# Products of the sample tile in 32-row column groups, maxima by transposes, and an even split of turned blocks

**Profiler page.** The page is one execution under the profiler, slowest core; times in us unless marked ns, Lnnn a source line. Parts: engine busy times, 40 slices in busy tenths (PEclk is TensorE's granted clock), DMA queues, the critical chain, the costliest instruction groups (busy, mean ns, idle before and its releaser), DMA issues. The chain is left out here.

```text
span 1272.0 us, 18311 instructions
## 1 busy us (share of the span) xinstructions
PE 1154.5 (91%) x5987; PEld 640.2 (50%) x5988; DVE 667.1 (52%) x1894; ACT 494.5 (39%) x911; POOL 405.4 (32%) x456
## 2 busy tenths in 40 slices
PE   6999999999999799889899899998389999999980
PEld 4645655555555477656686545555333333333320
DVE  5506578999991277267747622226712332233238
ACT  4425357556311222044525511113054444444427
POOL 0010001102898631188208164421113332332220
PEclk9997889999999789599999899998589999999995
DMA  9401000011111100130000154326038789886456
GB/s 354 170 20 33 1 1 1 1 33 34 34 33 36 51 2 5 29 138 2 2 1 2 41 210 164 145 91 258 39 102 255 237 290 297 256 272 222 82 149 214
DMA packets 36769, 136.96 MB, mean 108 GB/s; under 512 B 9626, under 2 KB 13258, under 8 KB 31834
## 3 DMA queue, kind: packets, MB, share of 16 engines
q1 hardware_dynamic: 29210, 108.79, 23.4%
q0 software_dynamic: 7488, 27.27, 9.1%
HBM read 101.24 MB, written 34.80 MB: 107 GB/s over the span
## 5 line engine op out<-in xcount | busy, mean ns | idle before, releaser
L524 PE MATMUL p<-hT,p_wfm 128*128 128x512 f32 (+1 forms) x576 | 188.7, 490 | 0.0
L2387 PE MATMUL p_G<-p_wgu,p_xT 128*64 x416 | 184.8, 597 | 0.5 <-ACT p_xT L2312 0.5
L2389 PE MATMUL p_G<-p_high_gu,p_xT 128*64 128x512 f32 x416 | 184.8, 597 | 0.0
L524 PEld LDWEIGHTS p<-hT,p_wfm 128*128 128x128 f32 x576 | 96.7, 190 | 92.8 <-issue 92.5
L2208 POOL DMA_INDIRECT sum_rows<-p_ys,p_dest_of x26 | 55.7, 2144 | 197.5 <-DVE p_ys L2249 197.5
L2322 ACT COPY p_high_gu<-p_wgu 128x1024 f32 x104 | 101.0, 1042 | 39.4 <-issue 36.7
L2387 PEld LDWEIGHTS p_G<-p_wgu,p_xT 128*64 128x64 f32 x416 | 55.0, 137 | 109.4 <-issue 109.4
L807 DVE TENSOR_SCALAR_CACHE_REDUCE key_bias<-p_score,p_trial 128x272 bf16<-128x272 f32 (+4 forms) x155 | 108.4, 759 | 1.1
L534 PE MATMUL p<-p_wtm,hT 128*128 128x399 f32 x288 | 106.4, 530 | 0.0
L2411 PE MATMUL p_Y<-p_wd,p_heT 128*64 x208 | 93.5, 592 | 3.3 <-DVE p_high_d L2265 3.3
L2413 PE MATMUL p_Y<-p_high_d,p_heT 128*64 128x512 f32 x208 | 93.6, 592 | 0.0
(11 more groups left out here) (475 smaller groups left out, 2144.0 us busy)
## 6 DMA issues: line engine op xcount, KB each, us to landing
p_wgu<-in_w_gu SPq DMA_DIRECT2D x16, 2048.0 KB, 9.4
p_wd<-in_w_down SPq DMA_DIRECT2D x16, 1024.0 KB, 13.1
p_wfm<-in_w_fm SPq DMA_DIRECT2D x13, 512.0 KB, 4.1
p_x<-in_x SPq DMA_DIRECT2D x9, 512.0 KB, 12.1
h_rows<-p_x SPq DMA_DIRECT2D x9, 512.0 KB, 12.4
p_h<-h_rows SPq DMA_DIRECT2D x9, 512.0 KB, 3.3
h_rows<-p_h SPq DMA_DIRECT2D x9, 512.0 KB, 2.6
sum_rows<-p_h SPq DMA_DIRECT2D x9, 512.0 KB, 4.0
```

The source lines that it names most:

```text
L524: mm = nc.tensor.matmul(ps[3 * u + c][:, 0:b - a], w[:, u, k, :], m.hT[:, k, a:b], start=k == 0, stop=k == KD - 1)
L2387: nc.tensor.matmul(pG[u][low, :], xT[:, u, k, low], wgu[:, ds(slot, 1), k, :].rearrange("p a n -> p (a n)"), start=k == 0, stop=k == KD - 1)
L2389: mm = nc.tensor.matmul(pG[u][high, :], xT[:, u, k, high], high_gu[:, u, k, :], start=k == 0, stop=k == KD - 1)
```

**Starting point.**

- median of 3 runs: 1270.09 us (1269.67 to 1273.88)
- profiled execution: 1273.79 us, its span 1272.0 us
- TensorE (PE) busy: 1154.5 us, 91% of the span
- VectorE (DVE) busy: 667.1 us, 52%
- ScalarE (ACT) busy: 494.5 us, 39%
- granted TensorE clock, mean of the span: 0.928
- granted clock by slices of 31.8 us: 9 (full) in most, 5 in the slice from 509 to 541 us
- VectorE idle before the mask (L1582) until the last of the sample's logits (L1659): 10.2 us

**Reference program.**

```python
# GLA, mLSTM: products of each stream's queries with its carried state
o   = einsum('bhts,bshv->bthv', att, v) + einsum('bthd,bhdv->bthv', q * exp(b), S0)
num = einsum('btsh,bshv->bthv', qk, v) + sp[..., None] * einsum('bhvd,bthd->bthv', C0, q)
# DSA: index scores and logits against each stream's cached keys
raw    = einsum('bthi,bsi->bths', qi, ki_all)
iscore = einsum('bth,bths->bts', wi, relu(raw))
logits = einsum('btkgd,btnkd->btkgn', q, k_sel) * DH_C ** -0.5
```

**Change tried.**

- The sample's products take 32 columns of the stationary operand (the rows of two streams) rather than 128, and write those 32 rows of PSUM. The even streams come first, one in each of four column groups, and open the sums; the odd ones follow and close them. This holds for the index scores, the GLA and mLSTM states and the DSA logits.
- The maxima of the mLSTM rows are spread by a transpose of the broadcast column rather than by a matmul with the identity.
- The turned blocks of a head are split evenly over its banks: 9 blocks as 3, 3, 3 rather than 4, 4, 1; 6 as 3, 3; 5 as 3, 2. A bank that holds the block of 16 meta tokens together with others is turned and copied with 128 rows.

```diff
@@ -124,6 +124,14 @@
         self.o = at + (n + 31) // 32 * 32
         assert self.o <= self.end, (self.tag, name, self.o - self.end)
         return self.m.at(self.tag + name, shape, at, dtype)
+
+
+def pair_rows(i):
+
+    return slice(2 * SLEN * (i // 2), 2 * SLEN * (i // 2) + 2 * SLEN)
+
+
+EVEN_ODD = [i for odd in range(2) for i in range(odd, NSEQ, 2)]
 
 
 def over(ap, shape):
...
@@ -625,9 +633,9 @@
                             if t < NT:
                                 mm = nc.tensor.matmul(out[:, 0:b - a], m.fm[i_rows(h), F_QI, q_cols(t)], m.fm[i_rows(h), F_KI, a:b])
                             else:
-                                for j in range(NSEQ):
-                                    nc.tensor.matmul(out[:, 0:P], qiz[i_rows(h), j, :], kiC[i_rows(h), j, :],
-                                                     start=j == 0, stop=j == NSEQ - 1)
+                                for j in EVEN_ODD:
+                                    nc.tensor.matmul(out[pair_rows(j), 0:P], qiz[i_rows(h), j, pair_rows(j)], kiC[i_rows(h), j, :],
+                                                     start=j % 2 == 0, stop=j % 2 == 1)
                                 mm = nc.tensor.matmul(out[:, P:SK], m.fm[i_rows(h), F_QI, q_cols(t)],
                                                       m.fm[i_rows(h), F_KI, PROMPT:ALL])
                             mm.then_inc(raw_ready, 1)
...
@@ -1308,8 +1316,9 @@
                         pe.wait_ge(s0_in, 16)
                         pe.wait_ge(attm_ready, t + 1)
                         for h in range(HA):
-                            for i in range(NSEQ):
-                                T.matmul(gO(h), gqz[g_rows(h), i, :], S0[g_rows(h), i, :], start=i == 0, stop=False, skip_group_check=True)
+                            for i in EVEN_ODD:
+                                T.matmul(bk[pair_rows(i), 1, DVA * h:DVA * h + DVA], gqz[g_rows(h), i, pair_rows(i)], S0[g_rows(h), i, :],
+                                         start=i % 2 == 0, stop=False, skip_group_check=True)
                             mm = T.matmul(gO(h), attm[:, t % 2, h, :], v_a(t, h), start=False, stop=True, skip_group_check=True)
                             if h < HA - 1:
                                 own.link(mm)
...
@@ -1333,7 +1342,7 @@
                     if t:
                         pe.wait_ge(diff_ready, t)
                     for p, e in every_two:
-                        mm = T.matmul(pM[:, 2 * e + p, :], over(M[:, slot(t), 2 * p + e:2 * p + e + 1], [P, P]), ident)
+                        mm = T.transpose(pM[:, 2 * e + p, :], over(M[:, slot(t), 2 * p + e:2 * p + e + 1], [P, P]), ident)
                     mm.then_inc(max_ready, 1)
                     if t:
                         pe.wait_ge(tot_ready, t)
...
@@ -1359,10 +1368,10 @@
                         pe.wait_ge(c0_in, 16)
                         pe.wait_ge(mqz_ready, 1)
                         for p in range(2):
-                            for i in range(NSEQ):
+                            for i in EVEN_ODD:
                                 for e in range(2):
-                                    mm = T.matmul(mI(e, p), mqz[m_rows(e), p, i, :], C0[m_rows(e), p, i, :], start=i == 0, stop=i == NSEQ - 1,
-                                                  skip_group_check=True)
+                                    mm = T.matmul(bk[pair_rows(i), 3 + e, 256 + VE * p:256 + VE * p + VE], mqz[m_rows(e), p, i, pair_rows(i)],
+                                                  C0[m_rows(e), p, i, :], start=i % 2 == 0, stop=i % 2 == 1, skip_group_check=True)
                     mm.then_inc(m_inter, 1)
                     pe.wait_ge(kw_ready, t + 2)
                     if t < NT:
...
@@ -1466,6 +1475,11 @@
 
             return [(META + P * j, P) for j in range(t + 1)] + [(0, META)] if t < NT else [(0, P), (P, P)]
         n_groups = lambda t: -(-len(blocks(t)) // 4)
+
+        def group(t, k):
+
+            size = -(-len(blocks(t)) // n_groups(t))
+            return size * k, blocks(t)[size * k:size * k + size]
         copied_to = [sum(n_groups(t) for t, h in heads[0:2 * p:2]) for p in range(NP + 1)]
         groups_to = [sum(n_groups(t) for t, h in heads[:g]) for g in range(len(heads) + 1)]
 
...
@@ -1557,9 +1570,9 @@
                     for k in range(n_groups(t)):
                         n = groups_to[g] + k
                         dve.wait_ge(turned, n + 1)
-                        part = bl[4 * k:4 * k + 4]
+                        first, part = group(t, k)
                         rows = max(x[1] for x in part)
-                        nc.vector.tensor_copy(pT[p % 2][0:rows, 4 * k:4 * k + len(part), 1, :],
+                        nc.vector.tensor_copy(pT[p % 2][0:rows, first:first + len(part), 1, :],
                                               pP[n % 2][0:rows, 0:len(part), :]).then_inc(second_copied, 1)
 
                 n_masked = 0
...
@@ -1653,22 +1665,21 @@
                             if t < NT:
                                 mm = nc.tensor.matmul(bank[:, 0:b - a], q, m.fm[rows, F_CK, a:b])
                             else:
-                                for c in range(NSEQ):
-                                    nc.tensor.matmul(bank[:, 0:P], qz[rows, j, c, :], kC[rows, c, :],
-                                                     start=c == 0, stop=c == NSEQ - 1)
+                                for c in EVEN_ODD:
+                                    nc.tensor.matmul(bank[pair_rows(c), 0:P], qz[rows, j, c, pair_rows(c)], kC[rows, c, :],
+                                                     start=c % 2 == 0, stop=c % 2 == 1)
                                 mm = nc.tensor.matmul(bank[:, P:SK], q, m.fm[rows, F_CK, PROMPT:ALL])
                             mm.then_inc(logit_ready, 1)
 
                 def turn(g):
                     t, h = heads[g]
-                    bl = blocks(t)
                     pe.wait_ge(exp_ready, g + 1)
                     for k in range(n_groups(t)):
                         n = groups_to[g] + k
                         if n >= 2:
                             of = max(x for x in range(g + 1) if groups_to[x] <= n - 2)
                             pe.wait_ge((first_copied, second_copied)[of % 2], copied_to[of // 2] + n - 2 - groups_to[of] + 1)
-                        part = bl[4 * k:4 * k + 4]
+                        first, part = group(t, k)
                         rows = max(x[1] for x in part)
                         for j, (a, _) in enumerate(part):
                             mm = nc.tensor.transpose(pP[n % 2][0:rows, j, :], logit[:, g % 4, a:a + rows], cols(m, "ident"))
```

More of the change, by code:

```diff
@@ L1621, in copies @@
                         act.wait_ge(turned, n + 1)
-                        part = bl[4 * k:4 * k + 4]
+                        first, part = group(t, k)
                         rows = max(x[1] for x in part)
-                        nc.scalar.copy(pT[p % 2][0:rows, 4 * k:4 * k + len(part), 0, :],
+                        nc.scalar.copy(pT[p % 2][0:rows, first:first + len(part), 0, :],
                                        pP[n % 2][0:rows, 0:len(part), :]).then_inc(first_copied, 1)
```

**Outcome.** The edit saved 2.4% of the run time.

| | before | after |
|---|---|---|
| median of the runs compared | 1269.88 us (4 runs) | 1240.40 us (4 runs, 1237.68 to 1242.38) |
| ratio, 95% interval | | 0.9763 [0.9742, 0.9784] |
| span of the profiled execution | 1272.0 us | 1238.4 us |
| mean granted TensorE clock of it | 0.928 | 0.935 |

What follows compares the result with a forecast made beforehand. TensorE was taken to set the pace where the change acts, 91% busy in the span. Savings of 6 + 7 + 8 + 4 + 3 + 1 = 29 us gave near 1,241 us; expected 1,243 us, range 1,234 to 1,256.

Steps and rivals of the forecast that it cites:

- That four groups share the array: Sample tile's products: 32-row products in four column groups run side by side, 28 to 64 ns a pass as bounds.
- The end of the recurrent phase: Sample's GLA and mLSTM products with cached states: 7 to 9 and 3 to 5 us saved, wholly on the path.
- The indexer: Sample's 32 small score products before the projections, 9.7 us for 64 passes: 6 to 8 us saved, 6 summed.
- The attention: Sample's 128 passes, 14.9 us: 7 to 11 us saved, 7 counted because VectorE then becomes the limit.
- The maxima: mLSTM maxima, two passes to one transpose, 36 times: 6 us of TensorE, 3 counted as VectorE is nearly as late.
- The even split: Turned blocks: same columns moved, a few waits for a bank shortened, 1 us saved.
- The way to the other side: Attention's sample stretch: granted clock falls to half, some 30 us more, 1,275 us; slower was given 0.02.

**Why the prediction was right.**

The forecast was 1,243 us within 1,234 to 1,256; the sum behind it came to 29 us, near 1,241. Measured were 1240.4 us, 29.5 us less than before.

The main cause: the sample tile's products with its caches and states are cut to 32 rows of output, so that four column groups of TensorE (32 of its 128 columns each) work at once. With this part alone the kernel took 1240.8 us, 0.9768 of before, where the whole change took 1240.4 us, 0.9763 of before. With two groups of 64 rows in place of four the kernel took 1245.9 us, and a head's 16 passes in the attention took 1.09 us; with four groups they take 0.64 us, at full width 1.86 us (14.9 us for 128).

**That four groups share the array, read from products that were already in the kernel: right.** The forecast took 28 to 64 ns a pass as bounds. 16 passes in 0.64 us, of which the last takes 0.27, are 25 ns from start to start (0.37 us over 15), just under the lower bound; four start within about 20 ns of each other, and the next four 109 ns after them. The traces have the whole scale, in ns per column of a pass: 0.85 for products of 128 columns of the array (512 columns in 435 ns), 0.43 for two groups (444 ns for a pair of passes of 512), 0.29 for three groups of only 16 columns (399 columns in 117 ns) and 0.22 for four of 32 (292 columns in 64 ns). The 16-column products are narrower than the 32-column ones and slower, since only three groups work: the number of groups counts, not the width. The Trainium skill says in "TensorEngine Tiling (Array Packing)", Tiling Modes, that different tiles of the array load weights and multiply in parallel; the trace agrees, with 0.85 against 0.22 ns a column.

**The end of the recurrent phase: 12 us forecast, 16.7 measured, a term that was too small.** From the sample's first GLA product to the first logits the two traces show 31.5 and 14.9 us (32.5 and 33.1 in two other traces with wide products, 14.6 to 15.9 in the others with four groups). The two groups of products lost 9.6 and 6.2 us instead of 8 and 4. That is because the forecast priced the new passes by the bounds for 128 to 292 columns, 28 to 64 ns, where these stream 64 or 65 columns and take some 14 ns (64 passes in 0.9 us). At full width the GLA passes had not been shorter for their 64 columns: 16 of them took 1.99 us at full clock, passes of 128 columns in the attention 1.86. For GLA narrowing is thus worth a factor of eight and not four; why the wide ones take that long was not tested. The forecast also left out the clock: the wide products ran for 4.3 us at full clock in the first trace, then at a granted 0.50 to the end of the phase. Put at full clock, the products alone would have lasted about 7 us less (an estimate: two heads of GLA at 1.99 instead of 3.67 us, and half of mLSTM's 7.1). The narrow ones meet little of it. That narrowing is what shortens the low clock there fits the traces, three with wide products and five with narrow ones, but no run shows it by itself.

**The indexer: 6 us forecast, 3.4 or about 6.3 measured, by where the low clock lies.** The forecast took 9.7 us, the busy time of the sample's scores, as their price, but more than half of it ran at the low clock in that trace. In a trace of the same wide products that, like the changed kernel's, met the scores at full clock (only the maxima were altered there) the stretch from the first of them to the work behind the last took 8.13 us, against 4.80 in the changed kernel; from the index scores to the end of the projections these two took 309.9 and 306.5 us. In two other traces with narrow products the low clock came at the same places as in the trace before, the last time for a shorter stretch, and they took 311.8 and 311.5 us there, against 318.0. So of the 11.5 us between the traces before and after, about 8 belong to the low-clock stretches of one execution. Which of the two gains the timed runs have is not shown.

**The attention: 7 us forecast, 7.6 measured; the size was right and the reason wrong.** The sample's pairs took 26.1 us before and 18.5 with the products alone. The products themselves lost 9.8 us of busy time; some 2 us of it were given back where the array goes between 32-column and 128-column products (below). The forecast had counted 7 of 7 to 11 us because VectorE would become the limit there. It does not: TensorE's timeline shows no wait for it in the sample's pairs, only 0.4 to 0.6 us at a time for ScalarE's copies. That the two agree is luck.

**The maxima: 3 us forecast, none measured.** This step failed. The kernel before with transposes alone took 1.0004 of its time [0.9986, 1.0022]. The forecast saw that VectorE was nearly as late, and still counted half. The transposes end 0.5 us earlier, TensorE then waits 0.40 us for VectorE's totals, and the tile's period stays at 7.18 us.

**The even split: 1 us forecast, about 2 measured** (0.9982 [0.9961, 1.0003] by itself), so not clearly different from either 1 us or none in time. A pair of the longest tile waits once for a bank instead of three times, 0.3 us less, and tiles 7 to 4 of the attention took 101.5 to 103.4 us in the five traces with the split, 105.0 to 105.1 in the three without.

Sum: 16.7 + 3.4 + 7.6 + 0 + 2 = 29.7 us, or 32.6 with the larger gain in the indexer, against 29.5 measured and 29 summed in the forecast. That the total came so close is in part luck: one term was too small, one came to nothing, one was right for a wrong reason. The way to the other side, a granted clock of 0.50 through the attention's sample stretch, did not come: from 610 to 640 us it was 1.00 in the changed kernel.

**What to carry to other kernels.**

Where several small products write disjoint rows of one tile through zero-padded operands of full width, cut the stationary operand to the 32 rows that count: with 128 columns streamed, two groups about halved the time of a pass and four quartered it; in the GLA products, of 64 columns, four made it an eighth, since the wide ones had taken as long as passes of 128. The order of issue did not matter here. Price such a change from products of that shape that the kernel already has, at the number of columns that will stream and at the clock of that stretch. Before shortening one engine's step in a loop, look at which engine releases the next step: 0.5 us less on TensorE was worth nothing where VectorE came hardly earlier than it was needed.

**What the runs showed of the hardware.**

- The groups need no alternating issue: with pairs of neighbours in the same 32 rows 128 passes took 5.3 us against 5.1, and the kernel 1239.7 us.
- Going between shapes costs. In the attention a head's 16 narrow passes and the two wide ones behind them start 0.99 us apart (615.73 and 616.72 us in the trace after), where 16 passes of 25 ns and two of 128 columns at 0.85 ns would make 0.62: 0.37 us a head for the two switches, an estimate from these rows. The Trainium skill says in "TensorEngine Tiling (Array Packing)", Key Properties, that a change of the tiling mode drains TensorE, that is, has it run empty first; these 0.37 us agree with it.
- The low-clock stretches lie elsewhere from one kernel to the next. In the kernel before, 0.50 was granted from 430 to 450 us and again from 510 to 530; after, from 420 to 450, and 0.83 in each 10 us from 500 to 530; in the kernel with the products in the order of the streams it was granted from 430 to 440 and then 0.57 and 0.58 from 450 to 470. The recurrent prompt tiles took 68.1 to 74.2 us accordingly. What decides it stays open here, and a stretch of a single trace is to be compared with two or three others before its difference is put down to a change.
